# The output product of a hybrid layer: eight column blocks as four pairs in place of three pairs and two singles

**Profiler page.** One profiled execution on the slowest core, in us unless ns is written; L12 is line 12 of the kernel. 1 busy time (PEld: TensorE's weight loads), 2 busy tenths in 40 slices (PEclk: granted clock), 3 DMA queues, 4 the chain that ended last, 5 costly groups with the idle time before them and its releaser, 6 DMA issues.

```text
span 1736.5 us, 22267 instructions
## 1 busy us (share of the span) xinstructions
PE 1724.5 (99%) x7964; PEld 1432.7 (83%) x7964; DVE 1371.8 (79%) x1753; ACT 964.7 (56%) x1344; POOL 20.0 (1%) x33
## 2 busy tenths in 40 slices
PE   9999999999999999999999999999999999999997
PEld 7888888888888888888888888888888888888886
DVE  7547786688877777778887888888888988888876
ACT  7545554555556666655555556555555665465553
POOL 0000000000000000000000000000000000000000
PEclk9999999999999999999999999999999999999999
DMA  9757556565664444456656665666566656665674
GB/s 381 247 173 243 201 203 214 183 206 195 204 219 146 158 157 147 134 171 216 211 177 218 208 217 175 217 214 208 181 217 212 211 185 215 218 221 204 218 269 180
DMA packets 98336, 354.78 MB, mean 204 GB/s; under 512 B 10688, under 2 KB 11200, under 8 KB 97472
## 3 DMA queue, kind: packets, MB, share of 16 engines
q1 hardware_dynamic: 94480, 336.96, 57.0%
q10 hardware_dynamic: 3760, 16.52, 2.7%
HBM read 347.67 MB, written 5.77 MB: 204 GB/s over the span
## 4 chain that ended last, share of the span: by engine, by line
PE 99%; DMA 0%; DVE 0%; ACT 0%; DVEq 0%; POOLq 0%; issue 0%; SPq 0%; POOL 0%; ACTq 0%
PE acc_a L772 13%; PE acc_a L774 13%; PE acc_a L773 13%; PE acc_b L772 12%; PE acc_b L774 12%; PE acc_b L773 12%; PE bank_xy L773 4%; PE bank_xy L774 4%; PE bank_xy L772 4%; PE bank_z L773 2%; PE bank_z L772 2%; PE bank_z L774 2%; PE bank_v L772 2%; PE bank_v L773 2%; PE bank_v L774 2%; PE bank_z L1119 1%
## 5 line engine op out<-in xcount | busy, mean ns | idle before, releaser
L1831 DVE TENSOR_TENSOR w_split<-w_raw,w_split 128x1024 fp32r<-128x1024 f32 x471 | 572.2, 1228 | 202.4 <-ACT w_split L1306 199.1
L1306 ACT ACTIVATE w_split<-w_raw 128x1024 fp32r<-128x1024 f32 x470 | 492.3, 1056 | 323.2 <-PE acc_b L774 148.0
L772 PE MATMUL acc_a<-w_split,lhs_hi 128*128 128x512 f32 x892 | 350.7, 393 | 0.0
L774 PE MATMUL acc_a<-w_split,lhs_lo 128*128 128x512 f32 x892 | 347.8, 390 | 0.0
L773 PE MATMUL acc_a<-w_split,lhs_hi 128*128 128x512 f32 x892 | 347.6, 390 | 0.0
L772 PE MATMUL acc_b<-w_split,lhs_hi 128*128 128x512 f32 x814 | 320.2, 393 | 0.0
L774 PE MATMUL acc_b<-w_split,lhs_lo 128*128 128x512 f32 x814 | 317.2, 390 | 0.0
L773 PE MATMUL acc_b<-w_split,lhs_hi 128*128 128x512 f32 x814 | 316.9, 389 | 0.0
L774 PEld LDWEIGHTS acc_a<-w_split,lhs_lo 128*128 128x128 f32 x892 | 167.4, 188 | 35.6
L772 PEld LDWEIGHTS acc_a<-w_split,lhs_hi 128*128 128x128 f32 x892 | 167.5, 188 | 32.0 <-DVE w_split L1831 0.7
L773 PEld LDWEIGHTS acc_a<-w_split,lhs_hi 128*128 128x128 f32 x892 | 167.7, 188 | 30.8
(11 more groups left out here) (513 smaller groups left out, 2371.3 us busy)
## 6 DMA issues: line engine op xcount, KB each, us to landing
w_raw<-in_w_all SPq DMA_DIRECT2D x614, 512.0 KB
m_s_lo<-s_lo_kept ACTq DMA_DIRECT2D x4, 1536.0 KB, 7.8
wide<-in_x SPq DMA_DIRECT2D x8, 512.0 KB, 10.2
xres<-in_x ACTq DMA_DIRECT2D x8, 512.0 KB, 5.2
out_y<-wide SPq DMA_DIRECT2D x8, 512.0 KB, 3.6
gained_x<-in_x_cols_first SPq DMA_DIRECT2D x6, 512.0 KB, 8.1
toe<-in_toe_bias ACTq DMA_DIRECT2D x4, 512.0 KB, 6.5
gain_f<-in_final_norm_gain ACTq DMA_DIRECT2D x1, 2048.0 KB, 8.8
```

Of the source, the lines that this page charges most:

```text
L772: pe.matmul(dst, a[0], b[0], start=start, stop=False)
L774: return pe.matmul(dst, a[1], b[0], start=False, stop=stop)
L1306: act.activation(w_hi[:, cols], w_raw[:, cols], ACT.Copy).then_inc(hi_done, 1)
L1831: dve.tensor_tensor(w_lo[:, cols], w_raw[:, cols], w_hi[:, cols].bitcast(F32), ALU.subtract).then_inc(lo_done, 1)
```

**Old kernel.**

- time, median of 3 runs: 1739.01 us (1738.37 to 1739.07)
- the profiled execution's own time: 1738.52 us
- its span: 1736.5 us
- TensorE busy: 1724.5 us, 99%
- VectorE busy: 1371.8 us, 79%
- ScalarE busy: 964.7 us, 56%
- granted TensorE clock, mean: 0.998

**Task.**

```python
y_m = h_m.reshape(b_, t_, MLSTM_WIDTH) * jax.nn.silu(m_z.astype(f32))   # mLSTM half of mix
y_a = o_a.astype(f32) * jax.nn.silu(a_z.astype(f32))                    # attention half of mix
mix = jnp.concatenate([y_m, y_a], axis=-1).astype(x.dtype)
x = x + mix @ w_out                                                     # 4096 x 4096
return _rmsnorm(x, final_norm_gain)
```

**Modification.** The eight output blocks run as four pairs: 5, 6, 6 and 6 quads in sevens. The first pair takes the place of the first single block and of half a pair: its first twelve steps are plain, then come five quads, with two plain steps after the first and one after each other. The transposes, the last head's work and the input sums move to earlier steps. The last pair orders its steps so that its last four belong to the second block; the products shared by the pair, and the sums with them, now end in the last steps. The final gain is multiplied in six pieces of 1024 columns in the last pair's steps 14 to 28, and in a last piece of 512 columns after the sums of block seven and their squares.

```diff
-TWOS = 3
+TWOS = 4
-FEW_V = 4
+FEW_V, FEW_OUT = 4, 5
-MIX_EARLY, MIX_LATE = PAIRS - 2, 11
+MIX_EARLY, MIX_LATE = PAIRS - 2, 8
-SUM_ORDER, SUMS = (S1, S3, S2, S4), 5
+SUM_ORDER = (S1, S3, S2, S4)
+SUMS_RAW, SUMS_HI, SUMS_LO = (2, 3, 6, 6), (5, 6, 7, 7), (7, 7, 8, 8)
-GAINS = 8
+GAINS = (14, 18, 22, 26, 27, 28)
+GAIN_EARLY, GAIN_AT = 3 * D // 4, (1, 10)
+def outs_first(quads):
+    steps = [(c, h) for h in range(2) for c in range(quads, 8)] + [(c, 0) for c in range(8, 14)]
+    rest = [(c, 1) for c in range(8, 14)] + interleaved_by_block((14, 15))
+    for c in range(quads):
+        steps += [(c, 0), (c, 1)]
+        steps += [rest.pop(0) for _ in range(1 if c else 2)]
+    return tuple(steps + rest)
+def interleaved_by_block(quads):
+    return [(c, h) for h in range(2) for c in quads]
+def outs_last(quads):
+    own = [list(range(quads, PAIRS)) for _ in range(2)]
+    steps = [(own[h].pop(0), h) for h in range(2) for _ in range(2)]
+    for c in range(quads):
+        steps += [(c, 0), (c, 1)]
+        if c < quads - 1:
+            second = 1 if len(own[1]) > RING else 0
+            steps += [(own[0].pop(0), 0), (own[second].pop(0), second)]
+    return tuple(steps + [(c, h) for h in range(2) for c in own[h]])
...
+            two(out_two(0), ((seven_free, out_two(0).index), (ht_lo, 2 * PAIRS)), ((s_lo_done, 1),),
+                own_blocks(B_OUT - 1), pieces=columns)
+            for p in range(1, TWOS):
+                pe.wait_ge(seven_free, out_two(p).index)
+                two(out_two(p), ((eight_free, p),), end=TWO_STEPS - RING * (p == TWOS - 1))
...
+            for part in (2, 3):
+                shared_sums(TWOS - 1, part)
+            own_sums(TWOS - 1, 0)
+            last_gains()
...
+            def last_gains():
+                cols = slice(GAIN_EARLY, LAST)
+                dve.wait_ge(gf_in, 32)
+                dve.wait_ge(sq_done, N_OUT - 1)
+                for t in range(TT):
+                    last = dve.tensor_tensor(res[:, t, cols], res[:, t, cols],
+                                             gain_last[:, 0:LAST - GAIN_EARLY], ALU.mult)
+                last.then_inc(gained, 1)
...
-            add_residual(N_OUT - 1, B_OUT + 2, 16 * (TWOS + 2), [0])
+            last_own_sum(0)
...
-            add_residual(N_OUT - 1, B_OUT + 2, 16 * (TWOS + 2), [1])
+            last_own_sum(1)
```

More of the change, by code:

```diff
@@ L356, in hybrid_layer @@
         t_hi, t_lo = [at(n, Z + 8 * i, 4 * BW, F32R) for i, n in enumerate(("t_hi", "t_lo"))]
-        s_hi, s_lo = [forms(n, Z + 16 + 12 * i, F32R) for i, n in enumerate(("s_hi", "s_lo"))]
-        t_raw = at("t_raw", Z + 40, 3 * BW)
-        x1_copy = at("x1_copy", Z + 40, BW)
+        s_hi, s_lo = [forms(n, Z + 18 + 12 * i, F32R) for i, n in enumerate(("s_hi", "s_lo"))]
+        t_raw = at("t_raw", Z + 42, 3 * BW)
+        x1_copy = at("x1_copy", Z + 42, BW)
         kv_x = at("kv_x", Z + 30, 2 * len(SEVEN) * T)[:, :].rearrange("p (k t) -> p k t", t=T)
@@ L385, in hybrid_layer @@
         m_shared = [[m[:, t, :] for t in range(TT)] for m in (stage, m_gate)]
[L386 to L389, removed]
+        two_sums = at("two_sums", Z + 44, 2 * BW)
+        xres = at("xres", Z + 48, 2 * TT * BW)[:, :].rearrange("p (n a c) -> p n a c", n=2, a=TT)
+        squared = at("squared", Z + 56, BW)
+        gain_f = nc.alloc_sbuf_tensor_at("gain_f", [P, GAIN_EARLY], F32, offset=in_s_start)
+        gain_last = at("gain_last", Z, D - GAIN_EARLY)
         junk = at("junk", Z + 36, 1024)
@@ L480, in out_two @@
         def out_two(p):
-            a, b = [acc[0][0], acc[0][1], bx, bv], [acc[1][0], acc[1][1], by, bz]
-            own, shared = (b, a) if p % 2 == 0 else (a, b)
+            a, b = [acc[0][0], acc[0][1], acc[1][0], acc[1][1]], [bx, by, bz, bv]
+            own, shared = (a, b) if p % 2 == 0 else (b, a)
             n = gates_two(HEADS_M - 1)
-            return Two(TWO0 + p * TWO_STEPS, n.index + 1 + p, n.after() + p * len(SEVEN), len(SEVEN),
-                       interleaved(ORDER), (own[0:2], own[2:4]), shared, (s_hi, s_lo),
+            return Two(TWO0 + p * TWO_STEPS, n.index + 1 + p,
+                       n.after() + (FEW_OUT + (p - 1) * len(SEVEN) if p else 0),
+                       len(SEVEN) if p else FEW_OUT,
+                       (outs_first(FEW_OUT), interleaved(ORDER), interleaved(ORDER),
+                        outs_last(len(SEVEN)))[p], (own[0:2], own[2:4]), shared, (s_hi, s_lo),
                        (t_hi, t_lo, t_raw))
@@ L633, in hybrid_layer @@
         XC = 512
-        TWO0 = (B_OUT + 1) * PAIRS + EXTRA
-        LAST0 = TWO0 + TWOS * TWO_STEPS
+        TWO0 = B_OUT * PAIRS + EXTRA
         B_TWO = 4
@@ L1013, in eight @@
                 s = r % RING
+                if w.start == TWO0:
+                    pe.wait_ge(ht_lo, PAIRS + c + 1)
                 pe.wait_ge(lo_done, w.start + (r + 1))
@@ L1042, in w_tile @@
                 def w_tile(h, k):
-                    cols = slice((2 * (s + h) + k) * BW, (2 * (s + h) + k + 1) * BW)
+                    tile = 2 * ((s + h) % RING) + k
+                    cols = slice(tile * BW, (tile + 1) * BW)
                     return w_hi[:, cols], w_lo[:, cols]
@@ L1068, in seven, with two @@
                 passes(shared[P6][:, :], x_sum(S2), w_sum(3), first, final).then_inc(t_used, 1)
-            def two(w, shared_free=(), sums_free=(), own_free=None, full=False, pieces={}):
-                for r, (c, h) in enumerate(w.steps):
+            def two(w, shared_free=(), sums_free=(), own_free=None, full=False, pieces={}, end=None):
+                for r, (c, h) in enumerate(w.steps[0:end]):
                     for piece in pieces.get(r, ()):
@@ L1246, in _ @@
             gates(HEADS_M - 1)
[L1249 to L1264, removed]
@@ L1266, in _ @@
-            pe.wait_ge(seven_free, out_two(TWOS).index)
-            for c in range(PAIRS - RING):
-                pair(N_OUT - 1 + B_OUT, c, 0)
+            columns = piece_map(
+                *[(MIX_TURN + c - MIX_M, lambda c=c: mix_columns(c)) for c in range(MIX_M, MIX_EARLY)],
+                *[(MIX_LATE, lambda c=c: mix_columns(c))
+                  for c in range(MIX_EARLY, PAIRS)])
+            two(out_two(0), ((seven_free, out_two(0).index), (ht_lo, 2 * PAIRS)), ((s_lo_done, 1),),
+                own_blocks(B_OUT - 1), pieces=columns)
@@ L1269, in _ @@
+            for p in range(1, TWOS):
+                pe.wait_ge(seven_free, out_two(p).index)
+                two(out_two(p), ((eight_free, p),), end=TWO_STEPS - RING * (p == TWOS - 1))
+            w = out_two(TWOS - 1)
             for t in range(TT):
-                for c in range(PAIRS - RING, PAIRS):
+                for r in range(TWO_STEPS - RING, TWO_STEPS):
                     if t == 0:
-                        pe.wait_ge(lo_done, (N_OUT - 1 + B_OUT) * PAIRS + (c + extra + 1))
+                        pe.wait_ge(lo_done, w.start + r + 1)
+                    c, h = w.steps[r]
@@ L1273, in _ @@
                     for k in range(2):
-                        last = wide(0, t, 2 * c + k, c % RING, k)
+                        kk, toks = 2 * c + k, slice(t * P, (t + 1) * P)
+                        cols = slice((2 * (r % RING) + k) * BW, (2 * (r % RING) + k + 1) * BW)
+                        last = passes(w.own[h][t][:, :], (lhs_hi[:, kk, toks], lhs_lo[:, kk, toks]),
+                                      (w_hi[:, cols], w_lo[:, cols]), False,
+                                      w.closes(r, h, t) and k == 1)
@@ L1457, in split_seven @@
                 act.wait_ge(pe_used, q - RING + 2)
-                act.wait_ge(w_loaded[s + 1], loads(w, r))
-                cols = slice((2 * s + 3) * BW, (2 * s + 4) * BW)
+                other = (s + 1) % RING
+                act.wait_ge(w_loaded[other], loads(w, r + 1))
+                cols = slice((2 * other + 1) * BW, (2 * other + 2) * BW)
                 act.activation(w_hi[:, cols], w_raw[:, cols], ACT.Copy).then_inc(hi_done, 1)
@@ L1742, in squares, with first_residuals @@
                 square(1, n).then_inc(sq_done, 1)
[L1744 to L1756, removed]
+            def first_residuals():
+                act.wait_ge(ym_done, HEADS_M)
+                residuals(0)
@@ L1758, in residuals @@
             def residuals(p):
                 for i in range(2):
-                    fetch_residual(2 * p + 1 + i, i)
+                    fetch_residual(2 * p + i, i)
+            early = piece_map(
+                *[(MIX_TURN + c - MIX_M, lambda c=c: mix_hi(c)) for c in range(MIX_M, MIX_EARLY)],
+                *[(MIX_LATE, lambda c=c: mix_hi(c)) for c in range(MIX_EARLY, PAIRS)])
+            last_gates = merged(last_gates, piece_map(
+                *[(SUMS_HI[i], lambda f=f: input_sums_hi(f)) for i, f in enumerate(SUM_ORDER)],
+                (RESIDUAL, first_residuals)))
@@ L1762, in two_pieces @@
             def two_pieces(r):
                 p, r = divmod(r, TWO_STEPS)
[L1765 to L1769, removed]
```

(115 more changed lines are left out.)

**Estimate beforehand.** The prediction took TensorE, 99% busy, to bound the whole output product. Fifteen matmuls fewer (-3.4 us), a later end (+2.9) and first-pair waits (+2.5) gave +2 us, 1741.0 us, range 1735.6 to 1746.5.

**After the run.** Change in run time: +0.56%.

The changed kernel takes 1748.2 us (1746.9 to 1749.1) against 1738.4: ratio 1.0056, 95% interval 1.0044 to 1.0068, so 9.8 us slower. Timed again in a later session it took 1747.55 us, ratio 1.0053 (1.0036 to 1.0070).

A forecast was written before the change was run, and what follows sets the result against it.

The forecast's parts named there:

- The saving: In the output product, 23 quads in sevens in place of 18 remove fifteen matmuls, 3.4 us.
- The end: After the last low part, eight VectorE operations and a wait for squares delay the second tile's add by 2.9 us.
- The first pair: In the first pair, three periods lose about 1 us each and lead is little: 1 to 4 us, likeliest 2.5.
- The reason given for the periods: In the first pair, VectorE takes 7.3 us per quad and 1.15 per plain step, 8.4 together; TensorE needs 7.5.
- that nothing else would wait: In the output product, saving and end gave -0.5 us without other waits; only first-pair waits, likeliest 2.5 us, were added.
- The sum: Over the whole kernel, the terms together give +2 us, 1741.0 us; faster 0.13, same 0.52, slower 0.35.

The follow-up runs named there:

- the second trace: The changed kernel run again with no edit, in the session of the run with the short low parts: 1747.55 us.
- wider spacing: Against the changed kernel, the first pair runs four quads in sevens, each with two plain steps behind it, in place of five: 1743.31 us, ratio to before 1.0030.

**Why the prediction was wrong.**

The forecast was 1741.0 us with 1735.6 to 1746.5 as range; 1748.2 lies above it. The kernel became slower because the fifteen matmuls saved, 3.4 us, are paid for with 7 to 8 us of new waits of TensorE and with 4.1 us more after its last matmul. They arise because VectorE and the four-slot weight ring have too little room where the new sevens (two steps of a column-block pair in 21 matmuls in place of 24) and sums were put, and because two loads now run among them.

- *The saving.* Fifteen matmuls at 0.227 us, 3.4 us: right. Matmuls that don't wait still start 0.227 us apart.
- *The end.* The forecast had VectorE's eight operations of 512 columns and a wait for squares delay the last adds by 2.9 us. The mechanism was right: with four of the adds and the two gain multiplications left out, the time from TensorE's end to the end of the span went back from 14.2 to 10.1 us, and the time fell from 1748.2 to 1744.0. The term was 1.2 us too small. The last add came 3.6 us late and not 2.9, because VectorE reached these operations later than assumed: its last low part ended 8.5 us before TensorE's end in the old kernel and 7.1 us in the new one, where gain pieces and sums fill VectorE up to there. Another 0.5 us came behind that add, where the forecast had nothing: the stores took longer to land (4.0 us from issue in the median, 3.6 before and again with the sums left out).
- *The first pair.* The forecast had VectorE need 8.4 us for a quad and one plain step against TensorE's 7.5, three such periods lose about 1 us each, and set 1 to 4 us in all, likeliest 2.5; the trace has 4.5, the second trace 4.7. The three periods lost 2.7 us (2.9 in the second trace), close to the forecast. The other 1.8 us lie at the first two quads, where the forecast named a small lead of VectorE but no wait: VectorE idled 2.3 us ahead of quad two while two residual blocks (1 MB) loaded beside the weights. With that load moved, the waits at quad two were gone (it then cost 1.3 us at quad five, where it now ran); with two plain steps behind every quad, and one quad less, those of the periods were gone, 1.9 us stayed and the kernel took 1743.3 us.
- *The reason given for the periods* was VectorE's own work, and that is not enough. With 0.9 us of this work taken out of each period the time stayed (1747.3 against 1747.6 us), because the chain of a ring slot (VectorE frees it, the next load lands, the sums of the next quad begin) took 8.3 to 8.8 us itself. The two limits lie side by side, so that the number came out near although only one of them was seen; that was in part luck. No run shortened the slot's chain alone.
- *The step that failed most: that nothing else would wait.* The sum held no term for the two loads that run beside the weights, nor for the second and the last pair, and gave no reason for leaving them out. The residual load cost most of the 1.8 us above. The second pair waits 1.6 us: the gain load, moved from the plain steps ahead of the last single block into the quads, kept VectorE idle for 4.6 us; with the load moved out of the quads these waits are gone. The last pair waits 1.1 us; its VectorE is full (10.0 of 10 us from 1710 to 1720). That the gain pieces, put there by the change, cause this is likely, but no run took them out alone.
- *The sum.* Forecast -3.4 + 2.9 + 2.5 = +2; measured -3.4 + 4.1 + 4.5 + 1.6 + 1.1 = +7.9 in the first trace, +9.1 in the second. Of the 5.9 us between forecast and first trace, 4.5 are the waits without a term (1.8, 1.6 and 1.1), 1.2 the end and 0.2 the three periods. With wider spacing, both loads moved and the end sums left out the kernel takes 1737.6 us, ratio to the old one 0.9997 (0.9987 to 1.0006). Alone, wider spacing, moved loads and left-out end sums are worth 0.26%, 0.23% and 0.23%, together 0.59%: about 2 us less than their sum, where each interval reaches 2 us to either side. In the traces wider spacing alone also cut the second pair's waits, from 1.6 to 0.9 us, so part of it may be overlap; how much of it is scatter stays open.

On VectorE's durations the Trainium skill agrees: "VectorE: DVE Perf Modes" (section on the TRN2 errata) gives (N + 151)/0.96 ns for a float32 tensor_tensor of N columns; worked out, that is an estimate of 1224 ns at 1024 columns and 691 at 512, and the traces have 1.22 and 0.69 us. For the load, "DMA: Bandwidth & Descriptors" (section on the anatomy of one DMA) fits about 2.0 us fixed plus bytes/436e3 us, for transfers issued by GpSimd, another path than these take; an estimate by it is 3.2 us for one weight step of 0.52 MB, where the trace of the run with less VectorE work has 3.8 and 3.4 us from the free slot to the first sum, with a second load beside it.

**What to carry to other kernels.**

Where saved TensorE work is bought with work on another engine, compare the two engines over the period of the new pattern, and also the chain of a ring slot from free to filled to used: here a ring of four slots kept up with two plain steps per quad, and not with one. A load that cost nothing in a roomy stage (the gains, the residual) did cost time between dense steps; moving the gains out of them took the wait away, moving the residual within them only moved it. What stands before the last row norm must fit beside the last matmuls, counted from when its engine is really free.

**What the runs showed of the hardware.**

- A wait for an operand costs TensorE more than the idle time that the profile shows: where it gives 0.52 us, the start came 0.67 us late (the matmul before counts as busy for 0.39 us, where the next start is due after 0.227), and the start behind it another 0.11 us.
- The same beginning of the kernel does not always take the same time: the first row-norm operation on GpSimd started at 53.2 to 55.9 us in the eight traces, and the differences are still there when the output product has begun: in the seven traces with four pairs TensorE's first wait in the first pair came at 1425.6 to 1427.9 us, latest in the trace with 55.9.
- Among the dense quads, in the run with VectorE's low parts cut short, the weight stream moved about 300 to 420 GB/s in bursts of some 5 us and nothing in the 3 us between.
